# Weights and values of the mLSTM sums as split fp32r pairs, and its schedule moved forward by a quarter

## What was changed

The values v and the weights of the sums are kept as a high and a low fp32r part each. ScalarE makes the high part of v from both banks and VectorE the low part, in two pieces; for each head ScalarE then copies the weights into a high part (`weights`) and VectorE subtracts it from them for the low part. The sums run in three passes over these parts. The gate rows, the gate columns, the scans, and the scores and weights of heads 0 and 1 move to an earlier place among the quarters, and the weights buffer is free for the head after next when its high part has been copied.

```diff
@@ -1049,8 +1049,8 @@
     q, keys = ([ar_r[:, a + 1024 * p:a + 1024 * p + 1024].rearrange("p (h t) -> p h t", h=H) for p in range(2)] for a in (0, 2048))
-    v = [ar[:, 4096 + 1032 * i:5128 + 1032 * i].rearrange("p (t h n) -> p t h n", t=TT, h=2) for i in range(2)]
-    v_parts = [x[:, :, :, 0:ML_DV] for x in v]
+    v = [[ar_r[:, 4096 + 1032 * (2 * i + p):5128 + 1032 * (2 * i + p)].rearrange("p (t h n) -> p t h n", t=TT, h=2) for p in range(2)] for i in range(2)]
+    v_parts = [[v[i][p][:, :, :, 0:ML_DV] for p in range(2)] for i in range(2)]
     o = [ar[:, 8224 + 1024 * i:9248 + 1024 * i].rearrange("p (t n) -> p t n", t=TT) for i in range(2)]
@@ -1061,6 +1061,7 @@
     Wt = [w[:, a:a + 768].rearrange("p (d i n) -> p d i n", d=2, i=3) for a in (3072, 4096)]
+    W_parts = [[w_r[:, 1536 * b + 768 * p:1536 * b + 768 * p + 768].rearrange("p (d i n) -> p d i n", d=2, i=3) for p in range(2)] for b in range(2)]
     cols = m.small[:, 0:32].rearrange("p (k h d t) -> p k h d t", k=2, h=H, d=2)
@@ -1089,16 +1090,16 @@
 
-    proj = Projection(m, in_stream, ("gates", "split_turned", "split_turned", "head_rows", "head_rows", "row_sigmoid", "row_sigmoid"),
+    proj = Projection(m, in_stream, ("gates", "split_turned", "split_turned", "split_rows", "split_rows", "row_sigmoid", "row_sigmoid"),
                       {GATES: (G, gb), Q: q, K: keys, V: v_parts[0], V + 1: v_parts[1], O: o[0], O + 1: o[1]}, width={GATES: NG})
     n, tiles = len(MLSTM_UNITS), -(-m.column_count // P)
-    SCORES = ((3, 2), (4, 0), (4, 3), (5, 1))
-    WEIGHTS = ((3, 3), (4, 1), (5, 0), (5, 2))
+    SCORES = ((3, 1), (3, 3), (4, 3), (5, 1))
+    WEIGHTS = ((3, 2), (4, 0), (5, 0), (5, 2))
     SUMS = ((4, 1), (4, 2), (4, 3), (5, 0), (5, 1), (5, 2), (5, 3), (6, 0))
...
     with m.stage("mlstm", *proj.names, "bias_loaded", "exp_in", "exp_out", "gates_ready", "rows_turned", "m_ready", "em_ready", "back_turned",
-                 "columns_kept", "columns_turned", "columns_moved", "steps", "scored", "limited", "exp_done", "weights_made",
-                 "m_high", "m_split", "sums_ready", "factors", "scaled", "combined", "eps_added", "std_ready", "gated", "turned",
+                 "columns_kept", "columns_turned", "columns_moved", "steps", "scored", "limited", "exp_done", "weights_made", "weights_high", "weights_ready",
+                 "first_split", "m_high", "m_split", "sums_ready", "factors", "scaled", "combined", "eps_added", "std_ready", "gated", "turned",
                  "high_moved", "low_moved") as (block, s):
@@ -1160,14 +1161,15 @@
                     pe.wait_ge(s["scaled"], 2 * h + 2)
-                pe.wait_ge(s["weights_made"], 2 * h + 2)
+                pe.wait_ge(s["weights_ready"], h + 1)
                 pe.wait_ge(s["scalar_freed"], proj.scalar_count[V + h // 2])
...
                         k = blocks[i + d][0]
-                        last = pe.matmul(m.ps[:, 6 + t, 0:ML_DV + 2], Wt[h % 2][:, d, i, :], v[h // 2][:, k, h % 2, :],
-                                         start=(i == terms[d][t][0]), stop=(i == terms[d][t][-1]))
+                        for n, (a, b) in enumerate(PASSES):
+                            last = pe.matmul(m.ps[:, 6 + t, 0:ML_DV + 2], W_parts[h % 2][a][:, d, i, :], v[h // 2][b][:, k, h % 2, :],
+                                             start=(i == terms[d][t][0] and n == 0), stop=(i == terms[d][t][-1] and n == 2))
                 last.then_inc(s["sums_ready"], 1)
@@ -1185,9 +1187,9 @@
                 at = (u, k)
-                if at == (2, 0):
+                if at == (1, 3):
                     gate_rows()
-                if at == (3, 1):
+                if at == (2, 3):
                     gate_columns()
@@ -1220,6 +1222,13 @@
 
+            def weights(h):
+
+                act.wait_ge(s["weights_made"], 2 * h + 2)
+                if h > 1:
+                    act.wait_ge(s["sums_ready"], 2 * h - 2)
+                act.copy(W_parts[h % 2][0].rearrange("p d i n -> p (d i n)"), Wt[h % 2].rearrange("p d i n -> p (d i n)")).then_inc(s["weights_high"], 1)
+
             def scale(h):
@@ -1244,7 +1253,7 @@
                     act.activation(ab, ab, ACT.Ln, bias=ones[0:NG, 0:1]).then_inc(s["exp_out"], 1)
-                if at == (2, 3):
+                if at == (2, 2):
                     act.wait_ge(s["m_ready"], 1)
@@ -1257,6 +1266,8 @@
                     exponentials(SCORES.index(at))
+                if at in WEIGHTS:
+                    weights(WEIGHTS.index(at))
                 if at == (5, 3):
@@ -1295,7 +1306,7 @@
                 if h > 1:
-                    dve.wait_ge(s["sums_ready"], 2 * h - 2)
+                    dve.wait_ge(s["weights_high"], h - 1)
                 for d in range(2):
@@ -1306,6 +1317,9 @@
                     dve.scalar_tensor_tensor(W, scores[:, d:d + 3, :], ML_DK ** -0.5, W, ALU.mult, ALU.mult).then_inc(s["weights_made"], 1)
+                dve.wait_ge(s["weights_high"], h + 1)
+                high_part, low_part = (x.rearrange("p d i n -> p (d i n)") for x in W_parts[h % 2])
+                dve.tensor_tensor(low_part, Wt[h % 2].rearrange("p d i n -> p (d i n)"), high_part.bitcast(F32), ALU.subtract).then_inc(s["weights_ready"], 1)
 
@@ -1364,22 +1378,21 @@
                     dve.sem_inc(s["gates_ready"], 1)
-                if at == (2, 1):
+                if at == (2, 0):
                     dve.wait_ge(s["rows_turned"], 1)
...
                     scans(0)
-                if at == (2, 2):
+                if at == (2, 1):
                     scans(1)
...
                 if at == (3, 0):
-                    dve.wait_ge(s["m_high"], 1)
-                    dve.tensor_tensor(M_parts[1], M, M_parts[0].bitcast(F32), ALU.subtract).then_inc(s["m_split"], 1)
-                if at == (3, 1):
                     dve.wait_ge(s["back_turned"], 1)
...
                     dve.sem_inc(s["columns_kept"], 1)
+                    dve.wait_ge(s["m_high"], 1)
+                    dve.tensor_tensor(M_parts[1], M, M_parts[0].bitcast(F32), ALU.subtract).then_inc(s["m_split"], 1)
                 if at in SUMS:
@@ -1405,7 +1418,8 @@
             for i in range(2):
-                link(dve.tensor_copy(v[i][:, :, :, ML_DV:ML_DV + 2], ones[:, 0:8].rearrange("p (t h n) -> p t h n", t=TT, h=2)))
+                for p in range(2):
+                    link(dve.tensor_scalar(v[i][p][:, :, :, ML_DV:ML_DV + 2], ones[:, 0:8].rearrange("p (t h n) -> p t h n", t=TT, h=2), 1.0 - p, None, ALU.mult))
             for k in range(in_stream.ready_made, 4):
@@ -1988,8 +2002,8 @@
 
-    SCALAR = ("plain", "keys", "silu", "turned", "half_silu", "row_silu", "row_sigmoid", "index", "split_turned", "head_rows")
-    VECTOR = ("plain", "keys", "swapped", "paired", "index", "gates", "split_turned", "head_rows")
+    SCALAR = ("plain", "keys", "silu", "turned", "half_silu", "row_silu", "row_sigmoid", "index", "split_turned", "split_rows")
+    VECTOR = ("plain", "keys", "swapped", "paired", "index", "gates", "split_turned", "split_rows")
 
@@ -2035,7 +2049,7 @@
 
-        if kind in ("plain", "row_silu", "row_sigmoid", "head_rows"):
+        if kind in ("plain", "row_silu", "row_sigmoid", "split_rows"):
             for t in range(TT):
@@ -2100,8 +2114,8 @@
             act.copy(z[0].rearrange("p i t -> p (i t)"), flat).then_inc(s["scalar_freed"], 1)
-        elif kind == "head_rows":
-            act.copy(z[:, 0], banks[:, 0, :].rearrange("p (h n) -> p h n", h=2)).then_inc(s["scalar_freed"], 1)
+        elif kind == "split_rows":
+            act.copy(z[0], banks.rearrange("p t (h n) -> p t h n", h=2)).then_inc(s["scalar_freed"], 1)
         elif kind == "turned":
@@ -2131,9 +2145,14 @@
                               ALU.subtract).then_inc(s["vector_freed"], 1)
-        elif kind == "head_rows":
-            self.stream.wait_quarters(dve, 4 * u + 4)
-            dve.tensor_copy(z[:, 1], banks[:, 1, :].rearrange("p (h n) -> p h n", h=2)).then_inc(s["vector_freed"], 1)
+        elif kind == "split_rows":
+            dve.wait_ge(s["scalar_freed"], self.scalar_count[u])
+            for t in range(TT):
+                split = dve.tensor_tensor(z[1][:, t], banks[:, t, :].rearrange("p (h n) -> p h n", h=2), z[0][:, t].bitcast(F32), ALU.subtract)
+                if t == 0:
+                    split.then_inc(s["first_split"], 1)
+                else:
+                    split.then_inc(s["vector_freed"], 1)
         elif kind == "index":
```

## The program it belongs to

```python
def mlstm_chunked(q, k, v, ig, fg):
    ...
        s = jnp.einsum('bhtd,bhsd->bhts', qb, kb) * jnp.exp(logD - m_t[..., None])
        w_inter = jnp.exp(inter - m_t)
        num = jnp.einsum('bhts,bhsv->bhtv', s, vb) + w_inter[..., None] * jnp.einsum('bhtd,bhdv->bhtv', qb, C)
        den = jnp.sum(s, axis=-1) + w_inter * jnp.einsum('bhtd,bhd->bht', qb, n)
        h = num / jnp.maximum(jnp.abs(den), jnp.exp(-m_t))[..., None]
    ...

def mlstm_mixer(x, w_in, gate_b, norm_g, w_out):
    z = x @ w_in
    q, k, v, o, gates = jnp.split(z, [qk, 2 * qk, 2 * qk + D_MODEL, 2 * qk + 2 * D_MODEL], axis=-1)
    ...
    h_fwd = mlstm_chunked(q, k, v, gates[:, :, 0, 0], gates[:, :, 0, 1])
    h_bwd = flip_seq(mlstm_chunked(flip_seq(q), flip_seq(k), flip_seq(v),
                                   flip_seq(gates[:, :, 1, 0]), flip_seq(gates[:, :, 1, 1])))
    h = head_norm(h_fwd + h_bwd, norm_g).astype(x.dtype)
    return (jax.nn.sigmoid(o) * h) @ w_out
```

## The kernel as it stood

| | |
|---|---|
| median of three runs | 3079.1 us (3075.05 to 3088.07) |
| the profiled execution | 3079.1 us, span 3077.3 us |
| mean granted TensorE clock | 0.866 |
| PE busy | 2410.7 us (78%) |
| DVE busy | 1328.2 us (43%) |
| ACT busy | 987.4 us (32%) |
| DMA | 689.89 MB, mean 224 GB/s |

### Profiler output for the unedited kernel

The page is one execution under the profiler, slowest core; times in us unless marked ns, Lnnn a source line. Parts: engine busy times, 40 slices in busy tenths (PEclk is TensorE's granted clock), DMA queues, the critical chain, the costliest instruction groups (busy, mean ns, idle before and its releaser), DMA issues. The chain is left out here.

```text
span 3077.3 us, 34168 instructions
## 1 busy us (share of the span) xinstructions
PE 2410.7 (78%) x13405; PEld 1749.2 (57%) x13405; DVE 1328.2 (43%) x2112; ACT 987.4 (32%) x1632; POOL 40.9 (1%) x26
## 2 busy tenths in 40 slices
PE   8877565667576656546988988799879999987998
PEld 7642111136453111116876776688668888786787
DVE  5530000045630000024565555466477657565575
ACT  4410000024320000014434444444465455433553
POOL 0010000010010000000000000000000000000000
PEclk9967878788678786767898999899989999988999
DMA  6369999963169999964321433565415546462463
GB/s 233 140 265 421 421 422 422 421 258 116 51 272 421 421 421 421 421 275 119 108 92 69 144 124 123 154 203 187 153 55 191 191 157 211 132 182 77 138 217 116
DMA packets 269680, 689.89 MB, mean 224 GB/s; under 512 B 20946, under 2 KB 168354, under 8 KB 220273
## 3 DMA queue, kind: packets, MB, share of 16 engines
q1 hardware_dynamic: 269552, 688.13, 59.5%
HBM read 687.02 MB, written 5.28 MB: 225 GB/s over the span
## 5 line engine op out<-in xcount | busy, mean ns | idle before, releaser
L339 DVE TENSOR_TENSOR weight_quarters<-weight_ring,weight_quarters 128x1024 fp32r<-128x1024 f32 (+4 forms) x520 | 623.2, 1205 | 601.3 <-ACT weight_quarters L328 589.4
L328 ACT CAST weight_quarters<-weight_ring 128x1024 fp32r<-128x1024 f32 (+4 forms) x520 | 529.2, 1022 | 744.0 <-PE accumulators L2927 238.8
L2925 PE MATMUL accumulators<-xT_halves,weight_quarters 128*128 128x512 f32 x1408 | 501.8, 401 | 17.8 <-DVEq L2981 13.4
L1595 PE MATMUL accumulators<-weight_ring,arena 128*32 128x512 f32 x2048 | 338.9, 824 | 197.7 <-DMA weight_ring<-in_moe_w_up 103.0
L2927 PE MATMUL accumulators<-xT_halves,weight_quarters 128*128 128x256 f32 x1408 | 396.9, 282 | 0.0
L966 PE MATMUL accumulators<-weight_quarters,arena_halves 128*128 128x512 f32 x1552 | 362.5, 394 | 8.8 <-PEq L220 8.8
L1595 PEld LDWEIGHTS accumulators<-weight_ring,arena 128*32 128x32 f32 x2048 | 88.3, 145 | 440.1 <-issue 439.4
L966 PEld LDWEIGHTS accumulators<-weight_quarters,arena_halves 128*128 128x128 f32 x1552 | 295.4, 191 | 72.1 <-issue 9.9
L2925 PEld LDWEIGHTS accumulators<-xT_halves,weight_quarters 128*128 128x128 f32 x1408 | 267.7, 190 | 84.9 <-issue 14.9
L1595 PE MATMUL accumulators<-weight_ring,work 128*32 128x512 f32 x1024 | 175.5, 847 | 127.7 <-DMA weight_ring<-in_moe_w_down 126.4
L2027 PE MATMUL accumulators<-xT_halves,weight_quarters 128*128 128x256 f32 x1944 | 261.1, 296 | 11.9 <-PEq L220 6.4
(11 more groups left out here) (457 smaller groups left out, 2153.1 us busy)
## 6 DMA issues: line engine op xcount, KB each, us to landing
weight_ring<-in_moe_w_gate SPq DMA_DIRECT2D x64, 2048.0 KB, 19.2
weight_ring<-in_moe_w_up SPq DMA_DIRECT2D x64, 2048.0 KB, 21.1
weight_ring<-in_moe_w_down SPq DMA_DIRECT2D x64, 2048.0 KB, 20.8
weight_ring<-in_ffn_w_gate SPq DMA_DIRECT2D x44, 1024.0 KB, 5.3
weight_ring<-in_ffn_w_up SPq DMA_DIRECT2D x44, 1024.0 KB, 7.8
weight_ring<-in_ffn_w_down SPq DMA_DIRECT2D x20, 2048.0 KB, 8.3
weight_ring<-in_l_w_in SPq DMA_DIRECT2D x13, 2048.0 KB, 8.4
weight_ring<-in_mlstm_w_in SPq DMA_DIRECT2D x6, 2048.0 KB, 7.9
```

The lines of the kernel that those rows point to most:

```text
L328: act.copy(high, raw).then_inc(self.m.high_ready, 1)
L339: dve.tensor_tensor(low, raw, high, ALU.subtract).then_inc(self.m.low_ready, 1)
L1595: last = pe.matmul(acc[e * CAP:(e + 1) * CAP, half * BANK:(half + 1) * BANK], tokens, w4[e][:, c * D + half * BANK:c * D + (half + 1) * BANK],
L2925: pe.matmul(out.rearrange("p (x t) -> p x t", x=2), gs.quarter(k, 0)[:, c, :], m.xT_r[:, :, c, :], start=(c == 0), stop=False)
```

## A guess before measuring

TensorE was taken to pace the mLSTM stage, its losses reaching the end about one to one. Terms -3.5 + 3.4 - 1 + 0.6 + 2 = +1.5 us gave 3081 us, range 3070 to 3092, no change.

## Timing with the edit

New time over old: 1.006, so slower.

The kernel after takes 3095.69 us (median of nine runs, 3088.96 to 3101.41) against 3079.1 us of the kernel before (nine runs, 3065.28 to 3088.07). The ratio is 1.006, 95% interval 1.0041 to 1.0081 (the two medians alone give 1.0054): 0.6% slower. The profiled execution took 3096.06 us.

What follows compares the result with a forecast made beforehand.

Steps and rivals of the forecast that it cites:

- its silence on the clock: mLSTM stage: the prediction's sum had no term for TensorE's granted clock falling to half about its waits.
- 5.0 us of added waits: TensorE in the mLSTM stage: +3.4 ahead of heads 2 and 3, -1 small waits, +0.6 splitting v, +2 gate steps.
- 3.5 us saved in the sums: mLSTM stage: six fp32 instructions in 1.54 us become nine fp32r matmuls in 1.10; eight sums give back 3.5 us.
- TensorE's waits set the stage, and what it loses reaches the end about one to one: mLSTM stage, about 30 to 124 us: TensorE is the pace; expert prefetch starts when the stage has ended.
- The copy and subtraction of the weights lengthen TensorE's waits ahead of the sums of heads 2 and 3 by 1.7 us each, and splitting v adds 0.6 ahead of head 2: Between weights and sums: ScalarE copy 0.79 plus VectorE subtraction 0.92 us, unhidden, +3.4 us; splitting v +0.6 on VectorE.
- The gate rows, asked for one quarter earlier, cost 1 us, the gate columns 1 more: mLSTM stage: gates ready only at 33.85 us, matmuls behind that point start at 32.80: +1 us, about +1 at columns.
- The earlier scores and weights of heads 0 and 1 save 1 us of small waits: mLSTM stage: weighed one quarter earlier, heads 0 and 1 should hide the added copy and subtraction and save about 1 us.
- The forecast's case for slower: Second half's units: VectorE and ScalarE fall behind, some 12 weight quarters about 1.2 us late each, 3095 us; slower's chance 0.08.

## Looking back

### Why the prediction was wrong

The prediction was 3081 us, no change, range 3070 to 3092; measured were 3095.69 us, 0.6% slower. The main cause is that TensorE, which sets the pace of the mLSTM stage, waits more often and longer there, and that its clock falls to half about these waits (a granted clock of 0.50, 1.2 of 2.4 GHz). Idle time grew from 7.7 to 18.8 us. The clock loss, which is busy time multiplied by what the granted clock lacks of 1.00, grew from 1.5 to 15.0 us. So the stage reached the first of the matmuls that turn (transpose) the heads' results, the mark for its progress, 21.9 us later (139.58 against 117.72). In second profiles of both kernels the mark was 19.0 us later, with idle time 10.6 us and clock loss 10.3 us larger.

The share of the clock is shown by a run: with 57 matmuls whose results nobody reads put ahead of the four longest waits of the changed kernel, the granted clock stayed at 1.00, the clock loss was 0.0, the mark came at 128.30 us, and the kernel took 3081.89 us, inside the range of the prediction and 1.0016 times the time of the kernel before (0.9998 to 1.0033) instead of 1.006 (1.0041 to 1.0081). The 10.6 us at the mark that stayed over the kernel before are the waits themselves.

The step of the prediction that failed is its silence on the clock: it priced longer waits by their length alone, and gave no reason for putting what follows them at nothing, where 13.5 us were lost at the mark. Beside it two terms of its sum were mis-sized: it had 5.0 us of added waits where idle time grew by 11.1, and 3.5 us saved in the sums where about 0.2 were.

Step by step:

- *TensorE's waits set the stage, and what it loses reaches the end about one to one.* Right as far as the experts: 21.9 us at the mark, 22.4 at the last matmul with the gate and up weights of the first expert stage (608.4 to 630.8), 23.6 at that of the second (1313.8 to 1337.4). The end came 17.0 us later in the profiles. From that last point to the first matmul of the last feed-forward blocks (1984.4 us before) the kernel before took 670.6 us and in a second profile 664.0, the changed one 660.4 and 660.5. The code there is the same. Counted as above, in windows of 4 us, the clock loss in that part was 47.6 and 43.6 us before and 40.2 and 39.1 after, the idle time 141.0 and 137.5 before and 136.8 and 138.0 after: most of the difference goes with the granted clock. Why it differs is open; the variants lie between 660.1 and 667.1 us. So a time at the mark is no exact measure of the time at the end: the split with the old schedule, the new schedule with fp32 sums, the gate steps put back alone and the filled waits lay 9.2, 11.6, 13.6 and 10.6 us behind the kernel before at the mark, and 7.7, 8.1, 11.3 and 4.8 us in the medians (3077.11 us before).
- *A sum falls from 1.54 to 1.10 us, 3.5 us for eight.* Wrong. 1.54 us is a group's length, which reaches some 0.35 us into the next group; 1.10 us was a rate, from a group of many matmuls. The right measure is from the start of a sum to the start of the next group. Before, then after, both at full clock:

```profile
98.84 1.47 PE L1169 MATMUL accumulators<-arena,work 128*128 128x258 f32 x6
...
99.95 3.09 PE L2034 MATMUL accumulators<-weight_quarters,xT_halves 128*128 128x512 f32 x12
```

```profile
132.91 1.24 PE L1171 MATMUL accumulators<-arena_halves,work_halves 128*128 128x258 f32 x9
...
133.99 5.62 PE L2048 MATMUL accumulators<-weight_quarters,xT_halves 128*128 128x512 f32 x24
```

  That is 1.11 us for six fp32 instructions and 1.08 for nine fp32r ones. Eight sums save about 0.2 us: the faster format bought nothing.
- *The copy and subtraction of the weights lengthen TensorE's waits ahead of the sums of heads 2 and 3 by 1.7 us each, and splitting v adds 0.6 ahead of head 2.* Nearly right: +2.7 and +2.0 us (5.95 and 4.64 from 3.26 and 2.62). The chain that ends the first of them, after:

```profile
103.85 1.01 DVE L1319 SCALAR_TENSOR_TENSOR work<-accumulators,work 128x384 f32<-128x384 f32 x2
104.90 0.83 ACT L1230 CAST work_halves<-work 128x768 fp32r<-128x768 f32 x1 [5.79 <-DVE work L1319]
...
105.76 0.96 DVE L1322 TENSOR_TENSOR work_halves<-work,work_halves 128x768 fp32r<-128x768 f32 x1 [0.90 <-ACT work_halves L1230]
...
106.79 2.01 PEld L1171 LDWEIGHTS accumulators<-arena_halves,work_halves 128*128 128x128 f32 x9 [6.35 <-issue]
```

  0.83 and 0.96 us of work, where 0.79 and 0.92 were forecast, and up to 0.1 us at each handover. This row also shows what to look for: ScalarE sat idle for 5.79 us and then worked in series with VectorE.
- *The gate rows, asked for one quarter earlier, cost 1 us, the gate columns 1 more.* Too small. TensorE waited 2.40 us for the rows in one profile, 1.19 in a second, and 0.94 with the new schedule and fp32 sums. The forecast took the start of a timeline row (32.80 us) for the end of the quarter ahead; it was only the edge of the stretch asked for. In the three profiles that quarter ended at 32.19, 33.92 and 33.33 us, so the wait depends on how early TensorE comes. For the columns it waited 2.56 us in all three: VectorE gets to the scans only when TensorE has gone through quarter 0 of unit 2, the keys, and is then busy without a gap from 42.20 to 51.45 us with a weight quarter, the low part of q, the rows, two scans and another quarter.
- *The earlier scores and weights of heads 0 and 1 save 1 us of small waits.* Wrong. Before, one such wait of 0.85 us stood ahead of the scores of head 1; after, four of 0.41, 0.60, 1.01 and 1.27 us ahead of scores and sums, since they now come too soon for the low part of the keys, the weights, v and head 0's scaled result. With the gate steps put back and only the scores and weights left early, the mark was 4.4 us later than with all steps put back (131.28 against 126.90 us).
- *Nothing for the clock.* This is the step that failed: 13.5 us at the mark. The profile before had the sign in it: behind its wait of 3.26 us the six instructions of a sum took 2.54 us instead of 1.54, with a granted clock of 0.72 over 90 to 96 us.

The forecast's case for slower said 3095 us from weight quarters that come late. That the time was near it is luck, the mechanism was another: TensorE's long stops were at the steps of the mixer, none at a weight quarter.

Undone one at a time, both halves of the change cost: the split with the old schedule 9.2 us at the mark, the new schedule with fp32 sums 11.6 us, together 20.8, each in one profile. That the sum fits so well is in part luck, as the clock loss of the changed kernel alone moved from 15.0 to 10.3 us between two profiles. The timed ratios, 1.0015 and 1.0017, have intervals that just reach 1 (0.9999 to 1.0031 and 0.9999 to 1.0035).

The Trainium skill, page "TensorE: Matmul & The Clock Gate", section "HAM oscillation — how this bites in real kernels", tells of matmuls that start cold behind each wait, and prices it as the throttled time times one half. By that rule the trace agrees in size: twelve 512-column matmuls took 5.49 us at a granted clock of 0.50 and 3.0 us at 1.00, a loss of 2.5 us where half of 5.49 is 2.75. The same section of the Trainium skill ties the fall to longer waits than some here, and the measured waits decide: a wait of 2.56 us had half clock behind it in all three profiles that have it, one of 1.61 us in another, while one of 3.27 us had none in the second profile of the kernel before.

### What to carry to other kernels

Where TensorE sets the pace, count a wait twice: its own length, and the stretch at half clock that may follow; here the two cost about the same (11.1 and 13.5 us in one pair of profiles, 10.6 and 10.3 in another). A step moved earlier on TensorE gains nothing unless the engines that feed it are also earlier, and a copy on ScalarE followed by a subtraction on VectorE lies in full on the path if TensorE already waits for that head. Compare rates with rates: a group's length in the timeline reaches into the next group (1.47 us long where the next starts after 1.11), so measure from start to start.

### What was not expected of the hardware

- Half clock can outlast its cause by far. In the changed kernel's first profile it began within the wait of 5.95 us (100.87 to 106.82 us) and lasted from about 104 to 118 us, though TensorE was busy without a stop from 106.82 us on. At the same wait of 3.26 us it lasted about 14 us with only the schedule moved, 3.4 us in the kernel before, and not at all in a second profile of that (3.27 us).
- Matmuls whose results nobody reads are cheap when they stand in the waits. 57 of them, some 14 us of TensorE's time (groups of 2.23, 2.46, 4.83 and 4.38 us), brought the mark 11.3 us forward.
- The changed kernel's dips at 62 to 68 and 73 to 78 us followed waits of only 0.4 and 0.6 us; with the earlier waits filled they were gone too.
- Nine fp32r matmuls of 258 columns took 1.08 us, and the six instructions that do the same in fp32 1.11 us.
